# First attention by pairs of heads, fp32r biases and mask, buckets on VectorE, w_out begun before the last pair's values

**Profiler page.** The page is one execution under the profiler, slowest core; times in us unless marked ns, Lnnn a source line. Parts: engine busy times, 40 slices in busy tenths (PEclk is TensorE's granted clock), DMA queues, the critical chain, the costliest instruction groups (busy, mean ns, idle before and its releaser), DMA issues. The chain is left out here.

```text
span 1812.6 us, 27873 instructions
## 1 busy us (share of the span) xinstructions
PE 1523.2 (84%) x10983; PEld 918.3 (51%) x10984; DVE 698.8 (39%) x1312; ACT 420.9 (23%) x754; POOL 76.9 (4%) x86
## 2 busy tenths in 40 slices
PE   3999768887789899678978566559999899989998
PEld 2976532222123233222322111129998768879996
DVE  2536433323132422223233131335554545455554
ACT  2424311000000000000000000025444435254443
POOL 1009300000000000000000000000000000000000
PEclk9999779999899999789999888879999899999999
DMA  9755179999999998999999999982464721144460
GB/s 371 291 221 221 27 313 402 428 427 430 426 430 426 428 392 341 418 429 429 412 430 427 431 426 429 432 331 108 156 248 163 293 93 47 48 197 186 152 239 28
DMA packets 53874, 549.51 MB, mean 303 GB/s; under 512 B 4417, under 2 KB 5194, under 8 KB 41386
## 3 DMA queue, kind: packets, MB, share of 16 engines
q1 hardware_dynamic: 51240, 542.66, 72.2%
q0 software_dynamic: 1744, 3.53, 0.6%
q10 hardware_dynamic: 690, 0.48, 0.1%
HBM read 545.59 MB, written 1.07 MB: 302 GB/s over the span
## 5 line engine op out<-in xcount | busy, mean ns | idle before, releaser
L1159 PE MATMUL PS<-ring,HT 128*32 128x512 f32 x3008 | 371.6, 640 | 43.9 <-DMA ring<-in_w_gate_up 36.9
L1394 DVE TENSOR_TENSOR weights_low<-ring,weights_high 128x1024 fp32r<-128x1024 f32 x204 | 250.8, 1235 | 197.6 <-ACT weights_high L659 197.5
L920 PE MATMUL PS<-ht_high,weights_high 128*128 128x256 f32 x1024 | 294.6, 288 | 8.6 <-DVE weights_low L1394 5.3
L921 PE MATMUL PS<-ht_low,weights_high 128*128 128x256 f32 x1024 | 293.6, 287 | 0.0
L922 PE MATMUL PS<-ht_high,weights_low 128*128 128x256 f32 x1024 | 293.3, 286 | 0.0
L1159 PEld LDWEIGHTS PS<-ring,HT 128*32 128x32 f32 x3008 | 98.3, 117 | 294.2 <-issue 244.5
L659 ACT ACTIVATE weights_high<-ring 128x1024 fp32r<-128x1024 f32 x204 | 213.4, 1053 | 109.3 <-PE PS L922 105.4
L1674 DVE TENSOR_SCALAR arena<-PS 128x256 f32<-128x256 f32 x47 | 19.9, 424 | 553.8 <-PE PS L1159 553.8
L659 ACT ACTIVATE arena<-PS 128x256 f32<-128x256 f32 (+3 forms) x201 | 87.4, 439 | 516.4 <-PE PS L1205 346.5
L920 PEld LDWEIGHTS PS<-ht_high,weights_high 128*128 128x128 f32 x1024 | 200.6, 196 | 10.6 <-issue 10.5
L921 PEld LDWEIGHTS PS<-ht_low,weights_high 128*128 128x128 f32 x1024 | 200.6, 196 | 0.1
(11 more groups left out here) (251 smaller groups left out, 1446.3 us busy)
## 6 DMA issues: line engine op xcount, KB each, us to landing
ring<-in_w_gate_up SPq DMA_DIRECT2D x64, 4096.0 KB, 26.2
ring<-in_w_down SPq DMA_DIRECT2D x32, 4096.0 KB, 30.0
ring<-in_w_in SPq DMA_DIRECT2D x7, 4096.0 KB, 13.7
ring<-in_w_ada SPq DMA_DIRECT2D x6, 4096.0 KB, 14.5
ring<-in_ffn_wg SPq DMA_DIRECT2D x4, 4096.0 KB, 14.2
ring<-in_ffn_wu SPq DMA_DIRECT2D x4, 4096.0 KB, 19.2
ring<-in_ffn_wd SPq DMA_DIRECT2D x4, 4096.0 KB, 14.1
ring<-in_w_out SPq DMA_DIRECT2D x2, 4096.0 KB, 13.9
```

What stands on the lines that cost most here:

```text
L920: mm(out_, lhs[0], rhs[0], start=first, stop=False, **kw)
L921: mm(out_, lhs[0], rhs[1], start=False, stop=False, **kw)
L1159: ins = mm(PS[CH * t:CH * (t + 1), c % INL, :].rearrange("p (u n) -> p u n", u=2), XTE[b][c % INL][:, KT // 2 * half + k, :], w[:, k, :, q ...
L1394: v.tensor_tensor(low, w, high, ALU.subtract).then_inc(sem("split_low"), 1)
```

**Timings so far.**

| | value |
|---|---|
| time, median of 3 | 1813.31 us (1812.5 to 1813.45) |
| profiled execution, its time | 1814.41 us |
| profiled execution, its span | 1812.6 us, granted clock 0.934 |
| TensorE, VectorE, ScalarE, GpSimd busy | 1523.2, 698.8, 420.9, 76.9 us |
| 117.8 to 199.9 us: TensorE, VectorE, ScalarE, GpSimd busy | 72.07, 45.26, 28.21, 59.11 us |
| the same stretch: granted clock, DMA share | 0.90, 0.43 |
| 199.9 to 224.2 us (w_out): TensorE busy, granted clock | 24.30 us, 0.91 |
| 257.3 to 1207 us (experts): DMA share, GB/s | 0.98, 415 |
| HBM read | 545.59 MB |

**Computes.**

```python
# 8 forget heads: a bias by key, c = cumsum(log_f)
s = einsum('qd,kd->qk', q, k) * Dh ** -0.5 + c[q] - c[k]; s = where(k <= q, s, -inf)
# 8 heads with a relative bias (own block is all 256 keys)
s = einsum('qd,kd->qk', q, k) * Dh ** -0.5 + rel_bias[t5_bucket(q - k), h]; s = where(k <= q, s, -inf)
y = softmax(s) @ v                                 # 16 heads
x = x + gt_m * rms_norm(concat(y) @ w_out, g_post_mix)
y = moe_ffn(norm(x), w_router, ..., w_gate_up, ..., w_down, ...)   # 32 experts, top 4
# second block: its attention needs t5_bidirectional_bucket(pos[k] - pos[q]) at its start
```

**Patch.**

- Scores are made for two heads at a time, into two banks of one buffer, of which there are two (banks 0 and 1, 5 and 6). The products of the two heads stand next to each other in the order of the program: rows 0 to 63 and 64 to 127 for the scores, output rows 0 to 63 and 64 to 127 for the values. One maximum covers both heads.
- The forget bias is split in a high and a low part in fp32r, and it, the identity and the mask are multiplied in fp32r. The bias of the other 8 heads stays float32.
- The second attention's buckets are made on VectorE: distances ahead of the first norm, the steps ahead of the norm and between the first units.
- w_out's slab comes ahead of the last two ada slabs. Its first four pieces are split one by one during pairs 4 to 7, and multiplied ahead of the last pair's values; the last two pairs of values go to banks 1 and 0.
- The first expert's slab is the one loaded ahead, and the next slabs are requested in another order; the selector of the first expert's row and the parts of the expert biases are made before the norm instead of after the router.

The diff, cut to its core:

```diff
-        SCORE_BANK = (0, 1, 5)
+        SCORE_BANKS = ((0, 1), (5, 6))
+        ADA_BANK = (6, 6, 7, 7, 7, 5)
-        PR = [area(10240, 384), area(10624, 384), area(12288, 384)]
-        PRT = [area(11008, 384), area(11392, 384)]
+        PR = [area(10240 + 768 * j, 2, 384) for j in range(2)]
+        PRT = XNf[:, 0:768].rearrange("p (h n) -> p h n", h=2)
-        NCUM = area(12992, T)
+        CUM_PARTS = [part(f"cum_{n}", arena_at, o, T)[:, :] for n, o in (("high", 12992), ("low", 12288))]
+        ID_R, MASK_R = (part(n, arena_at, o, P)[:, :] for n, o in (("ident_r", 12544), ("mask_r", 12672)))
...
-        ADA, WIN, WOUT, MOE0 = [0, 1, 5, 6, 7, 8], [2, 3, 4], 9, 10
+        ADA, WIN, WOUT, MOE0 = [0, 1, 5, 6, 8, 9], [2, 3, 4], 7, 10
...
+        MIX_BANK = (4,) * 6 + (1, 0)
...
     (sync)
-                for g in (*range(1, WOUT + 1), MOE0 + 2):
+                for g in range(1, MOE0 + 1):
                     load(g)
 
-                sp.wait_ge(*release[WOUT])
...
+                for t in range(QUARTERS):
+                    small(BDN[CH * t:CH * (t + 1)], a["b_down"][0], "bdn_in")
+            for g in (MOE0 + 3, MOE0 + 1, MOE0 + 2):
+                load(g)
 
             with sp.Fori(0, NE // 4 - 1) as i:
...
     (gpsimd: buckets)
-            link(pool.tensor_tensor(REL, REL, BKX, ALU.add))
...
-            for step_at in TWO_SIDED:
-                link(pool.tensor_scalar(RTMP, REL, float(step_at), None, ALU.is_ge))
-                link(pool.tensor_tensor(BKX, BKX, RTMP, ALU.add))
-            pool.wait_ge(sem("att_mm"), NHEAD)
+            pool.wait_ge(sem("att_mm"), NHEAD // 2)
+            pool.wait_ge(sem("buckets"), 1)
             link(pool.tensor_copy(BK, BKX))
...
     (scalar)
+            act.wait_ge(sem("buckets"), 1)
+            for p in range(NHEAD // 2 + 1):
+                if p < NHEAD // 2:
+                    b = p % 2
+                    m, total_of = ST[:, 16 + 4 * b:20 + 4 * b], ST[:, 24 + 4 * b:28 + 4 * b]
+                    act.wait_ge(sem("att_max"), p + 1)
+                    if p >= 2:
+                        act.wait_ge(sem("att_turned"), p - 1)
+                    for qt in range(TT):
+                        keys = slice(P * qt, P * (2 * qt + 1))
+                        for n, bank in enumerate(SCORE_BANKS[b]):
+                            c = slice(2 * qt + n, 2 * qt + n + 1)
+                            ins = f(PR[b][:, n, keys], PS[:, bank, keys], ACT.Exp, bias=m[:, c], accum_out=total_of[:, c])
+                    ins.then_inc(sem("att_exp"), 1)
+                if p >= 1:
+                    act.wait_ge(sem("att_turned"), p)
+                    if p >= 2:
+                        act.wait_ge(sem("att_mixed"), p - 1)
+                    for n in range(2):
+                        ins = f(PRT[:, n, :], PS[:, 2 + n, 0:3 * P])
+                    ins.then_inc(sem("att_turned_sb"), 1)
+                if p == NHEAD // 2:
+                    act.wait_ge(sem("buckets_kept"), 1)
+                if p >= 2:
+                    mix_high(p - 2)
+                if 4 <= p < NHEAD // 2:
+                    split_until(PIECES0 + p - 4)
+            split_until(PIECES0 + 5)
...
     (tensor)
+            def scores(p):
+
+                kind, j, banks = p // 4, p % 4, SCORE_BANKS[p % 2]
+                if p >= 2:
+                    pe.wait_ge(sem("att_exp"), p - 1)
+                if p == 4:
+                    pe.wait_ge(sem("toep_in"), 16)
+                for qt in range(TT):
+                    keys = P * (qt + 1)
+                    into = [PS[:, b, P * qt:P * qt + keys] for b in banks]
+                    for n in range(2):
+                        o = slice(DH * n, DH * (n + 1))
+                        mm(into[n], QT[kind][o, j, qt * P:(qt + 1) * P], KTT[kind][o, j, 0:keys], start=True, stop=False)
+                    for n in range(2):
+                        h = 2 * p + n
                         if kind == 0:
-                            mm(bank, ident[:, t:t + 1].to_broadcast([P, P]), NCUM[:, 0:keys], start=False, stop=False)
-                            ins = mm(bank[:, qt * P:keys], ident, MASK, start=False, stop=True)
+                            for half in CUM_PARTS:
+                                mm(into[n], ID_R[:, h:h + 1].to_broadcast([P, P]), half[:, 0:keys], start=False, stop=False)
+                            ins = mm(into[n][:, qt * P:keys], ID_R, MASK_R, start=False, stop=True)
                         else:
-                            ins = mm(bank, FLIP, TOEP[:, t - 8, T - keys:T], start=False, stop=True)
-                    ins.then_inc(sem("att_mm"), 1)
-                for fn, *arg in extra.get(t, []):
-                    fn(*arg)
-                if t >= 3:
-                    h = t - 3
-                    pe.wait_ge(sem("att_turned_sb"), h + 1)
-                    if h % 2 == 0 and h:
-                        pe.wait_ge(sem("mix_low"), h // 2)
-                    o, kind, col = DH * (h % 2), h // 8, (h % 8) * DH
-                    pt, y = PRT[h % 2], PS[DH * (h % 2):DH * (h % 2) + DH, 4, :]
-                    mm(y[:, 0:P], V[kind][:, 0, col:col + DH], pt[:, 0:P], start=True, stop=True)
-                    mm(y[:, P:T], V[kind][:, 0, col:col + DH], pt[:, P:2 * P], start=True, stop=False)
-                    mm(y[:, P:T], V[kind][:, 1, col:col + DH], pt[:, 2 * P:3 * P], start=False,
-                       stop=True).then_inc(sem("att_mixed"), 1)
-                if 2 <= t < NHEAD + 2:
-                    h = t - 2
-                    pe.wait_ge(sem("att_norm"), h + 1)
-                    if h >= 2:
-                        pe.wait_ge(sem("att_turned_sb"), h - 1)
-                    for n in range(3):
-                        ins = nc.tensor.transpose(PS[:, 2 + h % 2, n * P:(n + 1) * P], PR[h % 3][:, n * P:(n + 1) * P], ident)
-                    ins.then_inc(sem("att_turned"), 1)
-            pe.wait_ge(sem("mix_low"), NHEAD // 2)
-            sum_rows([(p, n // 2 * 2, n % 2) for n, p in enumerate(wo1_pieces)], (MIXH, HTH), KT - 2)
+                            ins = mm(into[n], FLIP, TOEP[:, h - 8, T - keys:T], start=False, stop=True)
+                ins.then_inc(sem("att_mm"), 1)
+
+            def mix(p):
+
+                pe.wait_ge(sem("att_turned_sb"), p + 1)
+                if MIX_BANK[p] == 4 and p:
+                    pe.wait_ge(sem("mix_low"), p)
+                kind, col = p // 4, (p % 4) * 2 * DH
+                for seg, (kt, to, first, last) in enumerate(((0, slice(0, P), True, True), (0, slice(P, T), True, False),
+                                                             (1, slice(P, T), False, True))):
+                    for n in range(2):
+                        ins = mm(PS[DH * n:DH * (n + 1), MIX_BANK[p], to], V[kind][:, kt, col + DH * n:col + DH * (n + 1)],
+                                 PRT[:, n, seg * P:(seg + 1) * P], start=first, stop=last)
+                ins.then_inc(sem("att_mixed"), 1)
+
+            def turn_pair(p):
+                pe.wait_ge(sem("att_norm"), p + 1)
+                if p:
+                    pe.wait_ge(sem("att_turned_sb"), p)
+                for n in range(2):
+                    for c in range(3):
+                        ins = nc.tensor.transpose(PS[:, 2 + n, c * P:(c + 1) * P], PR[p % 2][:, n, c * P:(c + 1) * P], ident)
+                ins.then_inc(sem("att_turned"), 1)
+
+            pairs = NHEAD // 2
+            parts_at = {1: 2, 3: 3, 5: 4}
+            for p in range(pairs + 1):
+                if p < pairs:
+                    scores(p)
+                if p in parts_at:
+                    ada_rows(parts_at[p])
+                if p >= 2:
+                    mix(p - 2)
+                if p >= 1:
+                    turn_pair(p - 1)
+            todo = [(p, n // 2 * 2, n % 2) for n, p in enumerate(wo1_pieces)]
+            pe.wait_ge(sem("mix_low"), pairs - 2)
+            pe.wait_ge(sem("att_exp"), pairs)
+            pe.wait_ge(sem("ada_row"), 5)
+            for p, kt0, h in todo[:-4]:
+                tok_piece(p, (MIXH, HTH), kt0, lambda tt: 4 + 2 * tt + h, kt0 == 0, False)
+            mix(pairs - 1)
+            for tt in range(TT):
+                for p, kt0, h in todo[-4:]:
+                    if tt == 0:
+                        pe.wait_ge(sem("split_low"), p + 1)
+                        pe.wait_ge(sem("mix_low"), kt0 + 2)
+                    ins = tok_rows(p, tt, (MIXH, HTH), kt0, 4 + 2 * tt + h, False, kt0 == KT - 2)
+                    if tt == 1:
+                        ins.then_inc(sem("piece_mm"), 1)
+                if tt == 0:
+                    ins.then_inc(sem("first_rows_mm"), 1)
...
     (vector)
+            def distances():
+
+                dve.wait_ge(sem("pos_in"), 32)
+                v.tensor_scalar(POS_HI, POS_RAW, 16, None, ALU.arith_shift_right)
+                link(v.tensor_scalar(POS_LO, POS_RAW, 65535, None, ALU.bitwise_and))
+                v.tensor_copy(POS_HF, POS_HI)
```

(132 more changed lines are left out.)

50 lines of the change are left out of this document (7 added, 43 removed).

**Predicted.** DMA engines limit the experts' stream, but its late start, behind the first attention, sets the end. Attention 30 us less plus 5 us for expert_rows makes 35 us, 1 us given back: 1779 us, 1770 to 1791.

**Outcome.** Faster: a run takes 1.1% less time than it did.

| | before | after |
|---|---|---|
| time, median of 4 | 1812.9 us (1812.15 to 1813.45) | 1792.91 us (1790.66 to 1794.43) |
| ratio | | 0.9889, 95% interval 0.9872 to 0.9906 |
| span of the profiled execution | 1812.6 us | 1792.3 us |
| first score to first w_out product | 117.85 to 199.91: 82.1 us | 118.70 to 179.42: 60.7 us |
| w_out's products | 199.91 to 224.18: 24.3 us | 179.42 to 205.02: 25.6 us |

The kernel is 20 us faster, 14 us less than forecast. All of the gain is in the first attention (21.4 us); the stretches behind it are the same to 1.3 us each. The last row shows that the stream of experts is moved and not changed.

What follows compares the result with a forecast made beforehand.

Steps and rivals of the forecast that it cites:

- two terms of the sum: First attention: 52 us, 30 us less; TensorE's 4.91 us wait for expert_rows before the first expert: another 5 us less.
- the start of the experts' stream sets the end: Experts' weight stream, DMA-limited from about 300 us: whatever makes the first expert start earlier moves stream and end with it.
- two heads' products side by side, and fp32r, take time off TensorE: First attention: fp32r and side-by-side heads relieve TensorE; if heads do not run so, 1 to 2 us more a pair, 1790 us.
- a pair is bound by its softmax loop: First attention: maxima, exponentials, scaling take 5.2 us a pair, 42 us for eight; ada products and last chain add 10 us.
- the 4.91 us which TensorE stood before the first expert: Before the first expert: TensorE's wait for expert_rows goes as these are made during attention, another 5 us gained.
- the early pieces of w_out fill the last pair's wait: End of first attention: w_out's first four pieces fill the last pair's wait on TensorE; no separate size given.
- buckets on VectorE cost little: Bucket arithmetic moved to VectorE falls among units where VectorE is half idle; 1 us given back at the units.
- The strongest way to slower: First attention: two buffers make each pair run its chain alone, some 10 us, lowered clock; 91 us, 1817 us; slower 0.03.

**Why the prediction was wrong.**

The forecast was 1779 us (1770 to 1791); measured were 1792.9 us. The way and the place were right; two terms of the sum were not, the time of the attention and the wait before the first expert.

**That the start of the experts' stream sets the end: right.** From the first reload of a slot to the end it is 1544.1 us before and 1544.5 us after. In the six variants measured later it is 1541.8 to 1545.0 us, though the reload lies at 235 us in one of them and at 266 us in another. So a microsecond gained in front of the experts is one at the end, to within 3 us.

**That two heads' products side by side, and fp32r, take time off TensorE: right, and this is the main cause of the measured gain.** With nothing but the order of the two heads' products undone, the kernel took 1810.5 us, 17.5 of the 20 us lost. The forecast had priced that at 11 us (1 to 2 us a pair, 1790 us); it was 2.2 us a pair, about 1.5 us of it TensorE's products and a part of the rest a lower granted clock. With only the biases and the mask back in float32 it took 1798.9 us. With both undone, but the pairs, the buckets on VectorE and w_out's early start kept, it took 1810.7 us, which cannot be told from the kernel before (ratio 0.9989, 0.9972 to 1.0007). What each of the parts that were kept gives or costs alone is open. The Trainium skill's page TensorE: Matmul & The Clock Gate, in Part 3 on packing small matmuls, says that products on different row groups of the array run at the same time; the trace agrees: scores of 64 rows and 128 keys take 0.43 us for two heads next to each other and 0.38 to 0.42 us for one.

**That a pair is bound by its softmax loop, 5.2 us for each of the eight, 52 us in all: wrong, and this is the step that failed.** The stretch took 60.7 us, 8.7 us more. The softmax loop is not what bounds a pair: the first four took 22.0 us with two ada products, bound by TensorE, which was busy 22.0 of 22 us, and without the waits told here a later pair takes 4.4 us of TensorE's own products. The last four took 38.7 us with one ada product. They stood in a ring of waits through the engines' queues, each of which is worked off in the order of the program here, and the sum had no term for that: TensorE waited three times for the low part of the mixed values, 10.2 us in all. Both reasons were in the diff: VectorE's split of a w_out piece stands in its queue ahead of the next pair's scaling, and waits for ScalarE's half of the split, which waits for ScalarE's copies, which wait for TensorE's transposes; and the low part of the mixed values stands behind the maxima of a newer pair, while TensorE cannot write the values' only bank without it. The forecast added up the busy times of one pair and left out the order of the queues. With the split taken one pair later the kernel took 1784.3 us, with the low part ahead of the maxima 1789.1 us, with both 1779.1 us. No instruction was added or taken away by that, so these 13.8 us are waits that the order made, with what hangs on them: the low clock behind the waits (0.66 in 165 to 179.4 us, 1.00 with both moves), and 1.8 us of VectorE's time beside GpSimd, told next. That the kernel with both moves meets the forecast of 1779 us is luck: its attention took 48.2 us where 52 were forecast, and that made up for the wait before the experts, which gave 1.5 us where 5 were forecast.

A smaller wait lies in the same stretch. GpSimd's copy and its memset of 8 KB a partition run at 165.6 to 168.6 us, and VectorE's four scalings took 2.77 us there, against 1.01 us in the pairs before. These 1.8 us lie in TensorE's wait of 5.13 us. With only the low part moved ahead of the maxima the two still meet, and it is 2.77 us again; in the five other variants they do not meet, and the late pairs' scalings take 1.01 us. The Trainium skill's page SBUF — State Buffer, in its section on the two separate sides of it, says that VectorE and GpSimd share a pair of ports that one of them holds for a whole instruction; the traces agree in time and place, though no run took the memset away.

```profile
158.45 1.01 DVE L1640 TENSOR_SCALAR arena<-arena,stats 128x128 f32<-128x128 f32 x4
...
166.26 2.77 DVE L1640 TENSOR_SCALAR arena<-arena,stats 128x128 f32<-128x128 f32 x4
```

```profile
165.58 1.03 POOL L616 COPY arena<-arena 128x512 f32<-128x512 f32 x1 [28.66 <-PE PS L1072]
166.76 1.86 POOL L618 MEMSET arena<- 128x2048 f32 x1 [0.15 <-POOL arena L616]
```

**That the 4.91 us which TensorE stood before the first expert, put down to expert_rows, would go: wrong, and the second term that failed.** Only 1.5 us of the 5 went. These rows and the bias parts were ready over 40 us early, and TensorE still stood 3.46 us, now put down to "issue", which means that nothing in the profile released it. The same 3.4 to 3.5 us stand in every one of the six variants. Something at the entry to the loop over the experts takes that long and had been hidden under the named wait. What it is stays open; no run tried it. With w_out's products 1.3 us longer (the last pair's values, 0.8 us, now stand among them), these two terms account for nearly all of the 14 us that are missing.

**That the early pieces of w_out fill the last pair's wait: little.** From the end of the last scores to w_out's first product it was 18.1 us before (181.8 to 199.91) and 13.9 us after (165.5 to 179.42), because the first four pieces had to wait for TensorE's transposes of that last pair, which stand ahead of them in its queue and came last out of the ring. With both moves in VectorE's queue it was 6.7 us (160.9 to 167.53).

**That buckets on VectorE cost little: right.** Attention began 0.85 us later, where 1 us was forecast.

**The other side.** The strongest way to slower was that with two buffers each pair runs its whole chain alone, 10 us a pair. Nothing of it came: the first four pairs ran back to back.

**What to carry to other kernels.**

Before adding up a pipeline's busy times, write down each engine's queue for one turn and follow the waits round: any instruction that waits for something younger, placed ahead of something that is ready, closes a ring whose length is the sum over all engines (8.0 us here, where the busiest engine had 4.4). Products that use only half of TensorE's rows or columns are worth placing next to each other: the order of issue alone was worth 17.5 us, with the clock that came with it. And a wait named by its last releaser is only an upper bound for what its removal gives, as another may lie right behind it.

**What the runs showed of the hardware that was not expected.**

- Two float32 products of 64 rows for two heads take 0.43 us next to each other, where one alone takes 0.38 to 0.42 us. The same products with others between them lost this, so here the order of issue decides.
- The granted clock fell with TensorE fully busy: 1.00 in 119 to 126 us (6.70 of 7 us busy) and 0.77 in 126 to 140 us, so partly at 1.2 GHz (14.0 of 14 us busy), with the heads one after the other; in the changed kernel it was 1.00 from 119 to 141 us with the engine as full, and with float32 biases besides the heads in turn it was 1.00 in 126 to 140 us. Waits did not settle it alone either: after one of 5.13 us the changed kernel's value products took 1.55 us, the low clock, and after one of 3.37 us 0.88 us, the full clock; with the low part moved ahead, one of 3.14 us had 1.55 us behind it.
- fp32r products of 128 columns follow each other at 0.11 us (119.40 to 119.51), while float32 biases and mask in their place cost 0.93 us more a pair, though there are three fp32r products for two float32 ones.
- VectorE's four scalings of a pair took 2.77 us beside GpSimd's copy and memset, in both kernels in which they met, and 1.01 us in the other late pairs.
